# Three instead of four tiles in the weight-streaming phase of a hybrid attention block

## What was changed

The first phase takes three own tiles (FIRST = 3), with values for all three; the fourth own tile becomes the first of the streamed ones, writes its h into act_hi and act_lo, and its keys go to bank 1. Its x rows and columns are loaded behind the modulations and ahead of the last two weight blocks; its norm is spread over the partitions in block 6 and its h is made during block 7. Modulations 2 and 3 are summed one at a time, at the beginning of blocks 1 and 2, and no longer as a pair. Eight and one warm matmuls are taken out. The residual reads its own layout (x_own). The spread for the fifth tile comes after the fourth tile's keys.

```diff
-FIRST = OT
-LATE = FIRST - 1
+FIRST = OT - 1
-B_SUMS, B_FIRST = (0, 1, 2, 3), 3
+B_SUMS, B_FIRST = (0, 1, 2), 3
-WARM_UP, WARM_ON = 47, 15
+WARM_UP, WARM_ON = 39, 14
-FIRST_K, FIRST_V = (7, 5, 0, 1), (6, 2, 3)
+FIRST_K, FIRST_V = (7, 5, 0), (6, 2, 3)
-GROUPED = ((0,), (1,), (2, 3), (4, 5), (6, 7))
-SUM_AT = {0: 1, 1: 1, 3: 0, 5: 0}
+GROUPED = ((0,), (1,), (2,), (3,), (4, 5), (6, 7))
+SUM_AT = {0: 1, 1: 0, 2: 0, 3: 0, 5: 0}
...
-    return FIRST_K[t] if t < FIRST else (7 if t % 2 else 5)
+    return FIRST_K[t] if t < FIRST else 1 if t == FIRST else (5 if t % 2 else 7)
...
# SyncE: order of the loads
+            load_x(FIRST)
+            load_columns(FIRST)
             for n in range(2 * KT - 2, 2 * KT):
                 load_w(n)
-            load_x(FIRST)
-            load_columns(FIRST)
             load_x(FIRST + 1)
+            load_columns(FIRST + 1)
             load_x(FIRST + 2)
-            load_columns(FIRST + 1)
...
# TensorE: the first phase
+                for i, (weights, first_banks, done) in enumerate(((w_a, FIRST_K, k_done), (w_b, FIRST_V, v_done))):
+                    pe.wait_ge(w_split, 2 * j + 1 + i)
                     for t, bank in enumerate(first_banks):
-                        if weights is w_a and j in SUM_AT:
-                            if t == SUM_AT[j]:
+                        if j in SUM_AT:
+                            if i * FIRST + t == SUM_AT[j]:
                                 sum_mods(group_of(j + 1))
-                            if t == SUM_AT[j] + 2:
+                            if i * FIRST + t == SUM_AT[j] + 2:
                                 turn_mods(group_of(j + 1))
...
-                    if j == KT - 1 and weights is w_a:
+                    if j == KT - 2 and weights is w_a:
+                        pe.wait_ge(cols_made, KT)
                         spread_rstd(FIRST)
...
-            values(LATE)
             for t in range(FIRST, TILES):
-                if t + 1 < TILES:
+                if FIRST < t < TILES - 1:
                     spread_rstd(t + 1)
                 pe.wait_ge(h_split, h_seq(t, 1) + 1)
                 keys(t)
+                if t == FIRST:
+                    spread_rstd(t + 1)
                 values(t)
...
# ScalarE
+                if j == KT - 2:
+                    square_x(FIRST)
+            for half in range(2):
+                round_h(FIRST, half)
             square_x(FIRST + 1)
...
# VectorE, block j
+                if j == KT - 1:
+                    mean_x(FIRST)
                 make_first_h(j)
...
+                if j == KT - 1:
+                    for half in range(2):
+                        modulate(FIRST, half)
                 split_w(2 * j + 1)
                 if j + 1 < KT:
                     scale_x(j + 1)
-            mean_x(FIRST)
+            for half in range(2):
+                split_h(FIRST, half)
```

More of the change, by code:

```diff
@@ L129, in k_bank @@
 def k_bank(t):
-    return FIRST_K[t] if t < FIRST else (7 if t % 2 else 5)
+    return FIRST_K[t] if t < FIRST else 1 if t == FIRST else (5 if t % 2 else 7)
 def v_bank(t):
-    return FIRST_V[t] if t < LATE else (6 if t % 2 else 0)
+    return FIRST_V[t] if t < FIRST else (6 if t % 2 else 0)
 def key_turns(t, job):
-    late = [(LATE, "v"), (FIRST, "k"), (FIRST, "v"), (FIRST + 1, "k"), (FIRST + 1, "v")]
+    late = [(FIRST, "k"), (FIRST, "v"), (FIRST + 1, "k"), (FIRST + 1, "v")]
     return late.index((t, job)) if (t, job) in late else t - 1 if job == "k" else None
@@ L153, in build_program @@
     x_first_d = inp("x_first", [KT // 2, P, 2 * FIRST * P])
+    x_own_d = inp("x_own", [KT // 2, P, 2 * OWN])
     x_cols_d = inp("x_columns", [TILES - FIRST, P, KT * P])
@@ L355, in h_parts @@
         ks = slice(4 * half, 4 * half + 4)
+        if t < OT:
+            return (a[:, ks, t * P:(t + 1) * P] for a in (act_hi, act_lo))
         if t == HT:
@@ L453, in _ @@
                 load_w(2 * j - 1)
+            load_x(FIRST)
+            load_columns(FIRST)
             for n in range(2 * KT - 2, 2 * KT):
                 load_w(n)
-            load_x(FIRST)
-            load_columns(FIRST)
             load_x(FIRST + 1)
+            load_columns(FIRST + 1)
             load_x(FIRST + 2)
-            load_columns(FIRST + 1)
-            for t in range(LATE):
+            for t in range(FIRST):
                 store_v(t)
-            for t in range(LATE, TILES):
-                if FIRST + 1 < t + 2 < TILES:
+            for t in range(FIRST, TILES):
+                if t + 2 < TILES:
                     load_columns(t + 2)
-                if FIRST + 2 < t + 3 < TILES:
+                if t + 3 < TILES:
                     load_x(t + 3)
@@ L536, in _ @@
             for i in range(KT // 2):
-                sp.dma_start(x_res[:, 2 * i:2 * i + 2].rearrange("p k c -> p (k c)"), x_first_d[i]).then_inc(xres_in, 16)
+                sp.dma_start(x_res[:, 2 * i:2 * i + 2].rearrange("p k c -> p (k c)"), x_own_d[i]).then_inc(xres_in, 16)
             for n in range(NPIECE + PIECES + AHEAD, NW):
@@ L680, in turn_keys @@
                 elif t == 2:
-                    pe.wait_ge(qk_normed, FIRST)
+                    pe.wait_ge(qk_normed, FIRST + 1)
                 else:
@@ L740, in _ @@
                 pe.wait_ge(h_split, j + 1)
-                for weights, first_banks, done in ((w_a, FIRST_K, k_done), (w_b, FIRST_V, v_done)):
-                    pe.wait_ge(w_split, 2 * j + 1 + int(weights is w_b))
+                for i, (weights, first_banks, done) in enumerate(((w_a, FIRST_K, k_done), (w_b, FIRST_V, v_done))):
+                    pe.wait_ge(w_split, 2 * j + 1 + i)
                     for t, bank in enumerate(first_banks):
-                        if weights is w_a and j in SUM_AT:
-                            if t == SUM_AT[j]:
+                        if j in SUM_AT:
+                            if i * FIRST + t == SUM_AT[j]:
                                 sum_mods(group_of(j + 1))
-                            if t == SUM_AT[j] + 2:
+                            if i * FIRST + t == SUM_AT[j] + 2:
                                 turn_mods(group_of(j + 1))
@@ L751, in _ @@
                             last.then_inc(done, 1)
-                    if j == KT - 1 and weights is w_a:
+                    if j == KT - 2 and weights is w_a:
+                        pe.wait_ge(cols_made, KT)
                         spread_rstd(FIRST)
             def keys(t):
-                pe.wait_ge(qk_normed, t - 1 if t >= FIRST + 2 else FIRST_K.index(k_bank(t)) + 1)
+                if t > FIRST:
+                    pe.wait_ge(qk_normed, t - 1 if t >= FIRST + 3 else FIRST_K.index(k_bank(t)) + 1)
                 for k in range(KT):
@@ L764, in values @@
             def values(t):
-                if t == FIRST:
+                if t == FIRST + 1:
                     pe.wait_ge(qk_normed, FIRST_K.index(v_bank(t)) + 1)
                 else:
-                    pe.wait_ge(v_copied, 1 if t == LATE else t - 1)
+                    pe.wait_ge(v_copied, 1 if t == FIRST else t - 1)
                 for k in range(KT):
@@ L1051, in take_first @@
             def take_first():
-                nc.scalar.activation(rstd_bc[:], banks[:, B_FIRST], ACT.Copy).then_inc(first_taken, 1)
+                nc.scalar.activation(rstd_bc[:], banks[:, B_FIRST, 0:FIRST * P], ACT.Copy).then_inc(first_taken, 1)
             def round_first_h(j):
@@ L1062, in round_h @@
                 s = h_seq(t, half)
+                hi, _ = h_parts(t, half)
                 act.wait_ge(h_made, s + 1)
-                if t >= FIRST + 2:
+                if t >= OT + 2:
                     act.wait_ge(v_done, t - 1)
@@ L1068, in round_h @@
                     j, at = 4 * half + k, slice(k * w, (k + 1) * w)
-                    last = nc.scalar.activation(h_parts(t, half)[0][:, k, 0:w], hf[s % 2][:, at], ACT.Identity,
+                    last = nc.scalar.activation(hi[:, k, 0:w], hf[s % 2][:, at], ACT.Identity,
                                                 bias=b_col[:, int(t >= LT), j:j + 1])
@@ L1127, in _ @@
                     take_mods(group_of(j + 1))
-            square_x(FIRST)
+                if j == KT - 2:
+                    square_x(FIRST)
+            for half in range(2):
+                round_h(FIRST, half)
             square_x(FIRST + 1)
@@ L1132, in _ @@
             copy_v(0)
-            for half in range(2):
-                round_h(FIRST, half)
             copy_v(1)
@@ L1137, in _ @@
             copy_v(2)
-            copy_v(LATE)
-            round_keys(0)
-            square_heads(LATE)
             for half in range(2):
@@ L1383, in scale_x @@
                     dve.wait_ge(first_spread, 1)
-                    rows = banks[:, B_FIRST]
+                    rows = banks[:, B_FIRST, 0:FIRST * P]
                 else:
@@ L1392, in make_first_h @@
                 dve.wait_ge(cols_made, j + 1)
-                nc.vector.tensor_scalar(hf[j % 2][:], x_T[:, j], a_col[:, 0, j:j + 1], b_col[:, 0, j:j + 1],
```

(32 more changed lines are left out.)

## The program it belongs to

```python
shift, scale, gate = ada_params(c, w_ada[layer], b_ada[layer])      # silu(c) @ w_ada + b_ada
cshift, cscale, cgate = ada_params(c_ctx, w_ada[layer], b_ada[layer])
h = rms_norm(x, norm_g[layer]) * (1.0 + scale) + shift
hc = rms_norm(ctx, norm_g[layer]) * (1.0 + cscale) + cshift
z = h @ w_in[layer]
a_u, a_v, a_g, b_q, b_k, b_v, b_g = jnp.split(z, SPLIT_POINTS, axis=-1)
k = rms_norm(b_k.reshape(B, L, NA_HEADS, NA_HEAD_DIM), k_norm_g[layer])
v = b_v.reshape(B, L, NA_HEADS, NA_HEAD_DIM)
ck, cv = jnp.split(hc @ w_in[layer][:, KV_START:KV_END], 2, axis=-1)
```

## Where the time went without the edit

| | us |
|---|---|
| median of 3 runs | 362.33 (361.98 to 362.44) |
| the profiled execution, its own time | 362.43 |
| its span on the slowest core | 360.6 |
| TensorE busy | 354.5 (98%) |
| VectorE busy | 206.3 (57%) |
| ScalarE busy | 175.5 (49%) |
| GpSimd busy | 134.1 (37%) |
| first real product of the first phase starts at | 22.32 |

### Its profile

The page is one execution under the profiler, slowest core; times in us unless marked ns, Lnnn a source line. Parts: engine busy times, 40 slices in busy tenths (PEclk is TensorE's granted clock), DMA queues, the critical chain, the costliest instruction groups (busy, mean ns, idle before and its releaser), DMA issues.

```text
span 360.6 us, 6325 instructions; the slowest of 8 cores (359.1 to 360.6 us)
## 1 busy us (share of the span) xinstructions
PE 354.5 (98%) x2326; PEld 288.4 (80%) x2326; DVE 206.3 (57%) x474; ACT 175.5 (49%) x363; POOL 134.1 (37%) x128
## 2 busy tenths in 40 slices
PE   7999999999999999999999999999999999999996
PEld 7876687888888888888888888888778887877884
DVE  1464575586745744387537756433576785753652
ACT  4244334655553433443433666877557567663210
POOL 2100000334201211007137945777599797630000
PEclk9999999999999999999999999999999999999999
DMA  7999886144432280985744443555564644346332
GB/s 190 298 324 307 251 245 198 59 137 126 117 102 79 67 206 5 289 250 163 225 166 135 133 135 99 164 153 145 156 186 141 184 152 147 102 122 230 87 116 87
DMA packets 25487, 58.40 MB, mean 162 GB/s; under 512 B 2914, under 2 KB 7522, under 8 KB 24434
## 3 DMA queue, kind: packets, MB, share of 16 engines
q1 hardware_dynamic: 25458, 58.01, 53.6%
HBM read 53.94 MB, written 4.06 MB: 161 GB/s over the span
## 4 chain that ended last, share of the span: by engine, by line
PE 92%; DMA 4%; SPq 1%; DVE 1%; ACT 1%; issue 0%; POOL 0%; DVEq 0%; ACTq 0%
PE banks L362 25%; PE banks L363 23%; PE banks L364 23%; PE banks L912 5%; PE banks L875 5%; DMA w_raw<-weights 4%; PE banks L895 4%; PE banks L714 2%; PE banks L673 2%; PE banks L856 1%; PE banks L661 1%; PE banks L662 1%; PE banks L727 1%; SPq L412 1%; POOL w_a L617 0%
## 5 line engine op out<-in xcount | busy, mean ns | idle before, releaser
L1283 DVE TENSOR_TENSOR w_a<-w_raw,w_a 128x512 fp32r<-128x512 f32 x46 | 34.0, 753 | 37.9 <-ACT w_a L1025 37.9
L1025 ACT ACTIVATE w_a<-w_raw 128x512 fp32r<-128x512 f32 x64 | 38.4, 625 | 29.0 <-DMA w_raw<-weights 15.2
L362 PE MATMUL banks<-act_hi,w_a 128*128 128x512 f32 x128 | 51.5, 403 | 0.0
L363 PE MATMUL banks<-act_lo,w_a 128*128 128x512 f32 x128 | 49.9, 390 | 0.0
L364 PE MATMUL banks<-act_hi,w_a 128*128 128x512 f32 x128 | 49.9, 390 | 0.0
L569 POOL TENSOR_TENSOR h_rstd<-h_meansq,minus_half 128x8 f32<-128x8 f32 x14 | 23.9, 1709 | 52.9 <-DVE h_meansq L1329 52.9
L624 POOL TENSOR_SCALAR scores<-scores,rden 128x616 f32<-128x616 f32 (+1 forms) x32 | 27.8, 872 | 30.1 <-DVE rden L1602 30.1
L362 PE MATMUL banks<-w_a,act_hi 128*128 128x512 f32 x96 | 38.4, 400 | 0.1
L1569 DVE CUSTOM_DVE_ANT_0 scores<-banks,bias 128x616 f32<-128x616 f32 (+1 forms) x32 | 27.3, 856 | 18.1 <-PE banks L875 18.1
L597 POOL TENSOR_TENSOR bias<-mask,bias 128x360 f32<-128x360 f32 (+1 forms) x32 | 37.5, 1195 | 0.0
L363 PE MATMUL banks<-w_a,act_hi 128*128 128x512 f32 x96 | 37.4, 390 | 0.0
(11 more groups left out here) (143 smaller groups left out, 744.6 us busy)
## 6 DMA issues: line engine op xcount, KB each, us to landing
w_raw<-weights SPq DMA_DIRECT2D x72, 256.0 KB, 3.7
mod_blocks<-w_mod SPq DMA_DIRECT2D x8, 1024.0 KB, 10.9
w_gate<-w_gate SPq DMA_DIRECT2D x8, 512.0 KB, 5.2
bias<-rpb_rows SPq DMA_DIRECT2D x16, 240.0 KB, 3.0
v_win<-v_blocks SPq DMA_DIRECT2D x14, 240.0 KB, 3.7
bias<-rpb_rows SPq DMA_DIRECT2D x16, 180.0 KB, 2.5
x_t<-x_rows SPq DMA_DIRECT2D x5, 512.0 KB, 5.1
x_cols<-x_columns SPq DMA_DIRECT2D x5, 512.0 KB, 4.3
```

Source lines behind the costliest of these rows:

```text
L362: nc.tensor.matmul(bank, left[0], right[0], start=first, stop=False)
L363: nc.tensor.matmul(bank, left[0], right[1], start=False, stop=False)
L1025: nc.scalar.activation(w_slot(n)[:, 0, :], raw[n % RAW][:], ACT.Copy).then_inc(w_hi, 1)
L1283: nc.vector.tensor_tensor(w[:, 1, :], raw[n % RAW][:], w[:, 0, :].bitcast(F32), ALU.subtract).then_inc(w_split, 1)
```

## A guess before measuring

The prediction took TensorE, full from its first real product, as the bound, so time moves by the start and new gaps behind it: 362.3 - 2.1 + 0.8 = 361.0 us, range 359.9 to 362.4.

## On the chip

The edit cost 0.54% of the run time.

The changed kernel takes 364.24 us (median; 362.01 us before in the same comparison), a ratio of 1.0054 with a 95% interval of 1.0042 to 1.0067: slower by half a per cent, where 361.0 us was forecast.

A forecast was written before the change was run, and what follows sets the result against it.

The forecast's parts named there:

- The step that failed: Ahead of the first product: the warm-up matmuls are cut to match the earlier start; no separate size given.
- What bounds the kernel: From the first real product to the end of the stretch shown: TensorE full, 16.80 of 16.80 us between 54.2 and 71 us.
- The start, forecast 2.1 us earlier,: First product: 1.7 us from 0.5 MB less queued ahead of its weight load, 0.4 us from shorter passes.
- a weight load: Ahead of the first product: the load landing at 18.25 us comes 1.7 us earlier with one x tile less queued.
- narrower passes: Three passes before the first product shrink from 512 to 384 columns, saving 0.4 us after fixed costs.
- The cost behind the start, forecast at 0.8 us,: Behind the first product: new gaps from shorter first-phase blocks, the fourth tile's preparation and the fifth tile's spread, 0.8 us together.
- the fourth tile's h: End of first phase: eight 0.344 us modulate passes, rounding and splitting must fit behind block 6's spread; part of 0.8 us.
- the fifth tile's spread: After the first phase: this spread now comes after the fourth tile's keys; part of the 0.8 us of gaps.
- The strongest way to the other side: Faster blocks: modulations and weights late in three or four places, some 3 us of gaps, giving 363.2 us; slower given 0.13.

## Review

### Why the prediction was wrong

**The main cause.** The change takes eight and one matmuls on the identity out of the stretch that keeps TensorE busy until its first product. After it TensorE is idle 0.3 to 1.2 us ahead of modulation 0. In each of the four executions compared, two to five of the eight cores then had a lowered clock: in the profiled one the two ran at half clock for some microseconds (6.8 us on the slowest one) and began their first product late, the slowest at 23.16 us, where cores with full clock began at 18.85 to 19.79 us. The slowest core sets the time, so the kernel takes 364.24 instead of 362.01 us. With five such matmuls put into the idle time the changed kernel took 361.80 us and no core lost its clock. With the cut made alone in the kernel before, that one took 364.51 us beside 362.22 us. The cut of eight and the cut of one were not run apart; on the slowest core the clock had fallen at about 16.4 us, before the shortened second stretch began at 17.2 us, which points to the eight.

**The step that failed** was the one that the warm-up matmuls are cut to match the earlier start. It gave the cut no price, and took the matmuls for filler that costs nothing either way. What the runs showed in its place is a fall of the clock on two to five cores and 2.2 us of time. The number of these matmuls must match two things: the arrival of modulation 0, or the clock is at risk, and the moment when h is ready, since TensorE works through them in order and the first product stands behind them. On the slowest core the last 14 took 6.08 instead of 3.23 us, 2.85 of the 3.58 us that it lost to a core with a full clock; the turn of the modulation took 0.41 us more and its sums started 0.33 us later. And a fixed number does not end at a fixed time: in the one profiled execution of the changed kernel the 39 matmuls of the first stretch took 10.3 us on one core and 11.7 us on another, because a different part of them ran at half their later rate while the record of the granted clock stood at 1.00 (on core 3, 6 or 7 records in each microsecond from 3 to 6 us, 11 or 12 from 6 to 8 us).

**What bounds the kernel** was said rightly: TensorE is full from its first product on (16.64 of 16.80 us between 54.2 and 71 us). That is why a late start is never made up: from the first product to the end of the last one it is 335.87 us on the slowest core and 335.95 us on a core that started 3.58 us earlier.

**The start, forecast 2.1 us earlier,** came 1.9 us earlier on cores that kept their clock (mean 21.34 to 19.43 us). The size was right and the reason half right. The forecast took it from a weight load and narrower passes. The passes gave 0.4 us as forecast (0.68, 0.82 and 0.70 us before, 0.55, 0.71 and 0.56 us after), and h was ready 1.9 us earlier, also where the clock fell (mean over the eight cores 21.20 to 19.30 us); but the chain after goes through modulation 0 and TensorE's own work instead of the weight load. With the old number of warm matmuls the start gained only 0.4 us (20.90 us), and with the cut alone only 0.2 us on the cores that kept their clock, so the gain needs both the smaller x and the cut.

**The cost behind the start, forecast at 0.8 us,** was 0.8 us: from the first product's start to the last one's end 335.2 us pass before, 336.0 us after, and 336.0 and 335.9 us in the changed kernel with the idle time filled and with its warm stretches put back, but 335.1 us in the kernel before with the cut alone. It was forecast as gaps, and most of it is not, so that the size came out is in part luck. The waits seen up to 75 us are 0.17 us for the new spread in block 6 and, on core 4, 0.54 us for VectorE; the fourth tile's h and the fifth tile's spread, which the forecast named, cost no wait. The spread itself is 0.29 us of work that the fourth tile did not need before, and two single sums of 1.00 us replace a paired one of 1.85 us. Against these 0.6 us stands a gain, the wait for the paired modulations (next paragraph), 0.17 us in the mean. So about 0.5 of the 0.8 us are named; the rest was not traced.

**The strongest way to the other side** was put into modulations and weights that arrive late for faster blocks, 3 us in all. No such wait on a load stands in the first phase after: those of 0.18 to 0.51 us for the paired modulations, on four cores of the kernel before, are gone. The loss came ahead of the phase, in a stretch for which the prediction counted only gains.

**Without the falls** no run reached the forecast of 361.0 us. With the idle time filled the kernel took 361.80 us beside 362.22 us, no difference that can be told (ratio 0.9984 to 1.0004); the filling itself moved the mean start from 19.43 to 20.22 us. With the warm stretches put back it took 362.88 us, slower than before by 0.16% (1.0006 to 1.0026): its start is 0.4 us earlier, but 0.7 us more pass behind it. In the changed kernel's profiled execution the slowest core with a full clock has a span of 359.3 us, and the device time was 1.8 us above the longest span; that makes 361.1 us, as an estimate of what the change would give if the clock were kept at no cost. Whether a smaller filling keeps the clock and more of the gain was not tried.

### What to carry to other kernels

Matmuls that keep the clock up are part of the schedule: when work around them moves, look at where TensorE is idle ahead of the next wait, not only at their number. Filling the idle time itself, in front of the wait, kept the clock here. The filler left between that wait and the first real product is where a fallen clock cost most (6.08 instead of 3.23 us); whether the kernel can do without it was not tried. On eight cores a fall that hits two of them costs about as much as one that hits most: 2.2 us with two to five fallen cores, 2.3 us with four to seven. So read spans and clocks per core first.

### What the runs showed of the hardware

In the changed kernel's profiled execution an idle time of 1.21 us, with short matmuls on either side of it, was followed by a fall of the clock to one half on core 3, and one of 0.93 us on core 6, while core 5 with 1.11 us in the same execution kept it at 1.00: the length of the idle time alone does not decide. In the kernel before, core 7 kept its clock with 0.91 and 0.36 us idle; with the cut made alone in that kernel, core 2 fell with 0.90 and 0.21 us, and core 6 kept its clock with 0.53 and 0.90 us. What else decides was not found. The filling kept the clock on all cores in ten executions. Once fallen, the clock stayed down for microseconds although TensorE was fully busy (6.00 of 6.00 us from 18 to 24 us, at a mean of 0.57; 0.50 up to 23 us). In the first microseconds of the kernel the granted clock is recorded as 1.00 although TensorE works through the same matmuls at half the later rate (on core 3 after, 6 or 7 records in each microsecond from 3 to 6 us, then 11 or 12), so a slow beginning has to be read from the counts.
